# Per-chunk linear-attention outputs with 64-row products inside the last projection tile of each head

## What was changed

VectorE now writes the summed maps of the three pairs into `a_sum` and stops there: `a_diag`, the two multiplications for each pair of prompt chunks and two clears go. TensorE makes the outputs chunk by chunk: for each chunk and half of the channels one 128-row product with the state (not for the first chunk) and one 64-row product of `vg_tok` with the chunk's map, on rows 0 to 63 for even chunks and 64 to 127 for odd ones. They run in four groups (even chunks, then odd chunks, each for both halves `e`), one behind each of the first four steps of tile 15, where before they all ran between tiles 14 and 15. Odd groups wait for the even group of the same bank. The sum over `o_sq` follows the fifth step.

```diff
@@ -200,8 +200,7 @@
         vgT = sb("vgT", [P, 2, T], where=where)
         vg_tok = sb("vg_tok", [P, 3, GDV], where=where)
         a_msk = sb("a_msk", [P, NL + 1, CH], where=where)
-        a_sum = sb("a_sum", [P, CH], where=where)
-        a_diag = sb("a_diag", [P, T], where=where)
+        a_sum = sb("a_sum", [P, 3, CH], where=where)
         z = sb("z", [P, 2, T], where=where)
         rot = sb("rot", [P, 2, T], where=where)
         kr = sb("kr", [P, 2, T], where=where)
@@ -311,7 +310,7 @@
     pairs_done = sem("pairs_done")
     a_ready = sem("a_ready")
     og_done = sem("og_done")
-    sum_ready = sem("sum_ready")
+    og_even = sem("og_even")
     og_squared = sem("og_squared")
     og_sum = sem("og_sum")
     og_rstd = sem("og_rstd")
@@ -988,8 +987,6 @@
                     lo(tb, t + 2, KC)
                     if t == 0:
                         if j == 0:
-                            nc.vector.memset(a_diag[TS:P, TP:T], 0.0)
-                            nc.vector.memset(vg_tok[TS:P, 2, :], 0.0)
                             dve.wait_ge(rstd_ready, l * 3 + 1)
                         result(0)
                         stt(qg[:, :], big[0][:, 0:T], GDK ** -0.5, rstd[:, :], ALU.mult, ALU.mult).then_inc(result_read, 1)
@@ -1048,16 +1045,7 @@
                                 st.put(tt(a_msk[0:n, :, :], X[1 + pair][0:n, 0:(NL + 1) * CH].rearrange("p (a b) -> p a b", a=NL + 1),
                                           amask[0:n, :, :], ALU.mult))
                                 st.wait()
-                                by_level = a_msk[0:n, :, :].rearrange("p a b -> p b a")
-                                if pair == 2:
-                                    nc.vector.tensor_reduce(a_diag[0:TS, TP:T], by_level, AX.X, ALU.add).then_inc(a_ready, 1)
-                                    continue
-                                nc.vector.tensor_reduce(a_sum[:, :], by_level, AX.X, ALU.add).then_inc(sum_ready, 1)
-                                dve.wait_ge(sum_ready, at(2, pair + 1))
-                                for half, own in enumerate((K_A5 + 4, K_B5 + 4)):
-                                    ins = nc.vector.tensor_scalar(a_diag[:, pair * P + half * CH:pair * P + (half + 1) * CH], a_sum[:, :],
-                                                                  cst[:, own:own + 1], None, ALU.mult)
-                                ins.then_inc(a_ready, 1)
+                                nc.vector.tensor_reduce(a_sum[0:n, pair, :], a_msk[0:n, :, :].rearrange("p a b -> p b a"), AX.X, ALU.add).then_inc(a_ready, 1)
                         if t == 9:
                             out_tile(vz[:, 1, :], t)
                     if t in (10, 11):
@@ -1337,25 +1325,30 @@
                 def gla_outputs():
 
                     pe.wait_ge(state_ready, at(5, 4))
-                    pe.wait_ge(s_past_in, 16 * v)
-                    for e in range(2):
-                        out, ec = X[2 + e], slice(e * P, (e + 1) * P)
-                        for pair in range(3):
-                            cols = slice(pair * P, min((pair + 1) * P, T))
-                            last = mm(out[:, cols], vg_tok[:, pair, ec], a_diag[:, cols], start=True, stop=False)
-                            for c in range(2 * pair, min(2 * pair + 2, NCH)):
-                                if c:
-                                    old = S[:, c - 1, ec] if c < NCH - 1 else s_past[:, ec]
-                                    last = mm(out[:, c * CH:(c + 1) * CH], old, E[:, NL + 1, c * CH:(c + 1) * CH],
-                                              start=False, stop=c % 2 == 1 or c == NCH - 1)
-                        last.then_inc(og_done, 1)
+
+
+                    for parity, e in ((0, 0), (0, 1), (1, 0), (1, 1)):
+                        if parity:
+                            pe.wait_ge(og_even, at(2, e + 1))
+                        for c in range(parity, NCH, 2):
+                            out = X[2 + e][:, c * CH:(c + 1) * CH]
+                            ec = slice(e * P, (e + 1) * P)
+                            old = None if c == 0 else (S[:, c - 1, ec] if c < NCH - 1 else s_past[:, ec])
+                            if old is not None:
+                                if c == NCH - 1:
+                                    pe.wait_ge(s_past_in, 16 * v)
+                                mm(out, old, E[:, NL + 1, c * CH:(c + 1) * CH], start=True, stop=False)
+                            last = mm(out, vg_tok[chunk_rows(c), c // 2, ec], a_sum[chunk_rows(c), c // 2, :],
+                                      start=old is None, stop=True)
+                        last.then_inc(og_done if parity else og_even, 1)
+                        yield
                     pe.wait_ge(o_squared, at(4, 2))
                     mm(X[1][:, 0:T], ones, o_sq[:, :], start=True, stop=True).then_inc(o_sum, 1)
 
                 for t in range(MIX_N):
                     pe.wait_ge(result_read, rb + (t - 1 + CREDIT_RES))
                     tile(tb, t, x_hi, x_lo, chunk_wait=(xlo_ready, xc) if t == 0 else None,
-                         between={7: scores(0), 11: scores(1)}.get(t, ()))
+                         between={7: scores(0), 11: scores(1), 15: gla_outputs()}.get(t, ()))
                     if j == t == 0:
                         if l:
                             norm_sums(l * 3 + 1)
@@ -1418,8 +1411,6 @@
                     if t == 13:
                         att_transposes(1)
                         own_sum(4, X[5][:, 0:GDV]).then_inc(u_done, 1)
-                    if t == 14:
-                        gla_outputs()
                     if t == 15:
                         values(1, X[0])
                         pe.wait_ge(og_squared, 2 * v)
```

## The computation

```python
def gla_chunk(S, q, k, v, g):          # one chunk of C = 64 tokens, 4 heads
    b = jnp.cumsum(g, axis=2)
    o_state = jnp.einsum('bhcd,bhde->bhce', q * jnp.exp(b), S)
    ...
    o = o_state + (o_inter + o_intra).reshape(B, H, C, DV)   # A @ v, with A the chunk's own 64x64 map
    ...
    return S_new, o
```

## The kernel as it stood

| | |
|---|---|
| time, median of 3 runs | 1472.83 us (1471.29 to 1477.44) |
| profiled execution, its own time | 1472.83 us |
| its span, granted TensorE clock | 1470.9 us, 0.989 |
| PE busy | 1404.5 us (95%), 9699 instructions |
| DVE busy | 886.2 us (60%) |
| ACT busy | 621.9 us (42%) |
| chain that ended last | PE 71%, DVE 13%, DMA 5%, POOL 5%, ACT 3%, issue 2% |

### Its profile

One profiled execution on the slowest core, in us unless ns is written; L12 is line 12 of the kernel. 1 busy time (PEld: TensorE's weight loads), 2 busy tenths in 40 slices (PEclk: granted clock), 3 DMA queues, 4 the chain that ended last, 5 costly groups with the idle time before them and its releaser, 6 DMA issues.

```text
span 1470.9 us, 24851 instructions
## 1 busy us (share of the span) xinstructions
PE 1404.5 (95%) x9699; PEld 1341.0 (91%) x9699; DVE 886.2 (60%) x1476; ACT 621.9 (42%) x1037; POOL 243.1 (17%) x276
## 2 busy tenths in 40 slices
PE   5899899999899999999989999999999999999997
PEld 3799788998899999999978999989889999999997
DVE  4565756667556555545557576575756665564556
ACT  4344353444643433433443435434456343343343
POOL 0303003030005000012413030302100220000234
PEclk9999999999999999999999999999999999999999
DMA  6459876774344444544433887547444444444433
GB/s 160 106 88 114 103 136 131 114 133 102 110 152 143 143 143 155 163 148 143 140 97 106 129 118 108 131 106 136 97 127 134 143 152 143 144 150 165 158 129 101
DMA packets 195550, 191.25 MB, mean 130 GB/s; under 512 B 9126, under 2 KB 192236, under 8 KB 195468
## 3 DMA queue, kind: packets, MB, share of 16 engines
q1 hardware_dynamic: 192352, 181.76, 52.4%
q0 software_dynamic: 2688, 7.35, 1.3%
q10 hardware_dynamic: 428, 1.03, 0.2%
HBM read 181.45 MB, written 8.65 MB: 129 GB/s over the span
## 4 chain that ended last, share of the span: by engine, by line
PE 71%; DVE 13%; DMA 5%; POOL 5%; ACT 3%; issue 2%; ACTq 0%; DVEq 0%; SPq 0%; POOLq 0%
PE big L1218 21%; PE big L1220 20%; PE big L1219 20%; DMA w_raw<-in_w_in 5%; DVE w_lo L844 4%; POOL E L528 2%; POOL E L529 1%; POOL rot L535 1%; PE X L1501 1%; ACT w_hi L560 1%; PE X L1335 1%; DVE E L1033 1%; DVE E L1032 1%; PE X L1349 1%; ACT p L656 1%
## 5 line engine op out<-in xcount | busy, mean ns | idle before, releaser
L1218 PE MATMUL big<-x_hi,w_hi 128*128 128x320 f32 x1984 | 635.1, 320 | 21.2 <-DVE x_lo L1109 6.9
L1219 PE MATMUL big<-x_lo,w_hi 128*128 128x320 f32 x1984 | 617.8, 311 | 0.0
L1220 PE MATMUL big<-x_hi,w_lo 128*128 128x320 f32 x1984 | 617.8, 311 | 0.0
L844 DVE TENSOR_TENSOR w_lo<-w_raw,w_hi 128x1024 fp32r<-128x1024 f32 (+1 forms) x330 | 419.4, 1273 | 137.4 <-ACT w_hi L560 136.7
L1218 PEld LDWEIGHTS big<-x_hi,w_hi 128*128 128x128 f32 x1984 | 377.1, 190 | 39.4 <-issue 25.6
L560 ACT CAST w_hi<-w_raw 128x1024 fp32r<-128x1024 f32 x328 | 330.2, 1035 | 190.5 <-DMA w_raw<-in_w_in 91.7
L1219 PEld LDWEIGHTS big<-x_lo,w_hi 128*128 128x128 f32 x1984 | 377.2, 190 | 2.5
L1220 PEld LDWEIGHTS big<-x_hi,w_lo 128*128 128x128 f32 x1984 | 376.9, 190 | 0.0
L505 POOL TENSOR_TENSOR sqt<-xT 128x320 f32<-128x320 f32 x47 | 47.9, 1020 | 618.9 <-DVE xT L1166 422.6
L1218 PE MATMUL big<-h_hi,w_hi 128*128 128x320 f32 x352 | 109.1, 310 | 0.0
L1220 PE MATMUL big<-h_hi,w_lo 128*128 128x320 f32 x352 | 108.9, 309 | 0.0
(11 more groups left out here) (228 smaller groups left out, 1758.8 us busy)
## 6 DMA issues: line engine op xcount, KB each, us to landing
w_raw<-in_w_in SPq DMA_DIRECT2D x130, 512.0 KB, 8.1
w_raw<-in_w_f SPq DMA_DIRECT2D x120, 512.0 KB, 4.2
w_raw<-in_w_pb SPq DMA_DIRECT2D x16, 512.0 KB, 4.4
w_raw<-in_w_pa SPq DMA_DIRECT2D x16, 512.0 KB, 4.4
w_raw<-in_w_o SPq DMA_DIRECT2D x16, 512.0 KB, 4.4
w_raw<-in_w_ple_gate SPq DMA_DIRECT2D x16, 512.0 KB, 4.4
w_raw<-in_w_f SPq DMA_DIRECT2D x16, 384.0 KB, 3.5
k_raw<-in_cache_k SPq DMA_DIRECT2D x8, 256.0 KB, 9.6
```

Of the source, the lines that this page charges most:

```text
L844: tt(w_lo[:, t % 4, 0:nk, :], w_raw[:, (t // 2) % 2, 0:nk, (t % 2) * P:(t % 2 + 1) * P], w_hi[:, t % 4, 0:nk, :].bitcast(F32), ALU.subtrac ...
L1218: mm(out, wh, xh[:, k0 + k, :], start=start and k == 0, stop=False)
L1219: mm(out, wh, xl[:, k0 + k, :], start=False, stop=False)
L1220: last = mm(out, wl, xh[:, k0 + k, :], start=False, stop=stop and k == nk - 1)
```

## On the chip

Run time went up by 3.6%.

| | before | after |
|---|---|---|
| time, median | 1473.64 us (1471.29 to 1477.44, 4 runs) | 1527.57 us (1523.94 to 1530.89, 4 runs) |
| span and granted clock of the profiled execution | 1470.9 us, 0.989 | 1520.9 us, 0.967 |

The kernel became slower by 54 us: ratio 1.0363, 95% interval 1.0331 to 1.0396. The forecast was 1499 us, in a range of 1483 to 1510 us.

A forecast was written before the change was run, and what follows sets the result against it. TensorE was taken to bound the kernel, its output products adding straight to the time: 30.2 us for four more products and ten excursions in each of eight passes, less 3.2 us of waits, +27 us, 1499 us, range 1483 to 1510 us.

The forecast's parts named there:

- TensorE's program order bounds the stretch of the outputs and the last projection tile (tile 15), and no wait there could be hidden: Mix stage: output products stand in TensorE's program order, adding straight to time; no wait ahead that interleaving could hide.
- Four more products at 0.22 us: Linear-attention outputs: 18 products replace 14, each 0.22 us whatever its columns, adding 0.88 us a pass.
- 0.29 us for each excursion: Output products: going to 64 rows and back loses 0.29 us, ten times a pass, 2.9 us a pass.
- The sum took durations of full clock for the whole stretch: Outputs on TensorE: eight passes of 0.88 + 2.9 us, priced from the trace before, give 30.2 us.
- 3.2 us given back by the wait for VectorE's multiplications: VectorE loses 32 multiplications; TensorE waited for them only 3.2 us in all, which is subtracted.
- The outputs come later without a new wait: ScalarE's squares start later, but so does the end of tile 15; no new wait is counted.

## Afterwards

### Why the direction was right and the size was wrong

The forecast was slower, by 27 us to 1499 us; the kernel became slower by 54 us, to 1527.57 us, outside the range of 1483 to 1510 us.

**Main cause.** Half of the loss is the products themselves and half a lower clock behind them. With the ten products of a pass on 64 rows made on 128 rows in the same places, the kernel took 1480.61 us against 1473.32 us before the change. With the changed kernel's very products, only with their four groups wider apart, it took 1500.41 us and kept the full clock. With the change as it is, it took 1527.57 us. So four more products a pass cost about 7 us, the alternation between 64 and 128 rows about 20 us, and the clock, which fell to half in six passes of eight of the profiled execution, about 27 us (24.0 us by that trace). The 20 us are net: the alternation itself is 2.9 us a pass in the trace, 23 us, and the kernel with 128-row products pays some 4.7 us of delays behind VectorE's multiplications that the changed kernel no longer has.

**TensorE's program order bounds the stretch of the outputs and the last projection tile (tile 15), and no wait there could be hidden: right.** From the start of that work to the sum over the squares of the outputs the profile shows no wait of TensorE's products, before or after, and PE's share of the chain that ended last went from 71% to 84%.

**Four more products at 0.22 us: right.** With all 18 products of a pass on 128 rows, where the kernel before had 14, the kernel took 7.3 us more than before, against 7.0 us reckoned.

**0.29 us for each excursion (one or more 64-row products between 128-row ones), read from one such place in the trace of before: right.** In the changed kernel at full clock a product of the alternating kind takes 0.364 us; two of them are 0.73 us, which is 2 x 0.22 us and 0.29 us. A pass that kept its clock needs 12.48 us from tile 15 to the sum over the squares, before 8.71 us: 3.77 us more, where 3.78 us were reckoned. With the same products ordered so that a pass has five excursions for ten, it is 2.33 us more, and the kernel took 1490.25 us; the number of 64-row products did not change, so the price is that of the excursion. TensorEngine Tiling (Array Packing), a page of the Trainium skill, states under "Key Properties" that a change of the tiling mode drains TensorE. The trace fits it, with a next load that starts 0.14 to 0.15 us late on either side of a 64-row product; that the delay is this drain no run shows.

**The sum took durations of full clock for the whole stretch: this step failed.** It priced each product and each excursion as at 2.4 GHz and put the clock at nothing; the trace of before shows 1.00 in all these stretches, but the new mix of products was not in it. After the change the granted clock went from 1.00 to 0.50 while TensorE alternated between short 64-row and 128-row products, with one step of the projection tile between two groups; from then on an alternating product took 0.617 us for 0.364 us, and the projection tile behind it one product every 0.265 us for 0.15 us, until about 127.8 us in the first pass. Over the six passes it hit, the stretch lost 24.0 us against passes that kept the clock. With three steps of a projection tile between two groups, where the change has one, the same products and excursions left the clock at 1.00 in all eight passes, and the kernel took 1500.41 us, within 1.5 us of the forecast. In one block without any tile step between, the clock fell in all eight passes (1522.45 us). With five excursions for ten it fell in one pass, and with 128-row products alone in none. So it is the crowding of alternating products that brings the fall; which of their properties the clock answers to was not taken apart.

TensorE: Matmul & The Clock Gate, a page of the Trainium skill, states under "What's actually happening" that a monitor sets TensorE's clock by how busy the engine has been, with levels of 1.2 and 2.4 GHz. The trace agrees on the two levels, granted 0.50 and 1.00. The page lists the low level for an idle or cold engine; here the profile has PE busy in 4.00 of the 4.00 us ahead of the fall, without a wait (the ends of its products are modelled), and the measurement decides: a stretch that the profile calls fully busy can lose the clock.

**3.2 us given back by the wait for VectorE's multiplications: right in size at that place, and incomplete.** The view it was read from adds the idle time of weight loads (3.1 us) to that of products (0.2 us). From product to product, the delay ahead of the transposes of `vgT` was 2.7 us in eight passes, and it is gone. A second delay, ahead of the transposes of `vz`, went with it, 2.4 us. With the multiplications put back, both returned in seven of eight passes. Everything outside the stretch gave back 4.2 us of span together, as other waits changed as well: TensorE's products waited 12.7 us for the decay products `E`, where they had waited 9.7 us.

**The outputs come later without a new wait: right.** Cutting tile 15 into the same pieces with 128-row products cost no more than the four extra products, and putting the 64-row products back in one block between the tiles gained only 5 us of the 54.

Two sizes of the sum were thus right for the reason given, and the size of the whole was wrong for want of the clock. What stays open is why two passes of eight kept the clock in the profiled execution of the changed kernel, although they run the same instructions.

### What to carry to other kernels

A product on half the rows is not half the work: among 128-row products each excursion cost 0.29 us, more than a whole product with zeros in the other half (0.22 us), so padding a block to 128 rows can be the cheaper form, and if rows must be mixed, products of one kind belong together. When a change puts many short products of mixed rows close together, look at the granted clock of that stretch too, even where the profile shows no idle time: a sum of full-clock durations is then a lower bound. Here three steps of a projection tile between two groups, for one, kept the sum true. A duration taken from a single place of the trace held to a few per cent here, because the place had the same form as the new work.

### What the runs showed of the hardware that was not expected

TensorE's granted clock fell from 1.00 to 0.50 without any idle time in its records (whose ends are modelled), behind short float32 products that alternate between 64 and 128 rows; the same number of products on 128 rows in the same places left it at 1.00 in all eight passes. The low clock outlasted these products: in the first pass the last 64-row product started at 122.77 us, and dense projection products from 124.95 to 127.8 us still ran at half speed.
